# A two-block transformer kernel whose opening is put in another order: first weights before the rotary angles

**Trace summary.** One profiled execution on the slowest core, in us unless ns is written; L12 is line 12 of the kernel. 1 busy time (PEld: TensorE's weight loads), 2 busy tenths in 40 slices (PEclk: granted clock), 3 DMA queues, 4 the chain that ended last, 5 costly groups with the idle time before them and its releaser, 6 DMA issues. The chain is left out here.

```text
span 3051.1 us, 37429 instructions
## 1 busy us (share of the span) xinstructions
PE 2991.6 (98%) x13534; PEld 2431.6 (80%) x13534; DVE 1701.6 (56%) x2387; ACT 1110.1 (36%) x1724; POOL 314.9 (10%) x254
## 2 busy tenths in 40 slices
PE   7999999999999999999999999999999998989999
PEld 6888888778888887888888888888888775678887
DVE  6555565565655557555556455555546668463334
ACT  4222333562322234322232454232223545552223
POOL 1000200000200024000030000200003215500000
PEclk9999999999999999999999999999999999999999
DMA  5242222113323222432222212343222410122222
GB/s 184 90 150 97 90 90 90 58 58 111 145 97 138 97 86 87 151 138 102 88 100 97 82 39 78 110 145 138 97 94 79 167 69 29 42 70 97 96 97 82
DMA packets 86809, 301.58 MB, mean 99 GB/s; under 512 B 10272, under 2 KB 19616, under 8 KB 85536
## 3 DMA queue, kind: packets, MB, share of 16 engines
q1 hardware_dynamic: 86688, 300.02, 28.2%
HBM read 297.88 MB, written 2.10 MB: 98 GB/s over the span
## 5 line engine op out<-in xcount | busy, mean ns | idle before, releaser
L1134 PE MATMUL proj<-u_hi,w_hi 128*128 128x512 f32 x2616 | 1028.3, 393 | 28.2 <-DVE u_lo L1590 19.2
L1135 PE MATMUL proj<-u_lo,w_hi 128*128 128x512 f32 x2616 | 1020.3, 390 | 0.0
L1136 PE MATMUL proj<-u_hi,w_lo 128*128 128x512 f32 x2616 | 1020.3, 390 | 0.0
L1585 DVE TENSOR_TENSOR w_lo<-raw,w_hi 128x1024 fp32r<-128x1024 f32 (+4 forms) x567 | 658.2, 1164 | 493.7 <-ACT w_hi L657 484.3
L657 ACT ACTIVATE w_hi<-raw 128x1024 fp32r<-128x1024 f32 (+4 forms) x567 | 536.6, 955 | 340.7 <-PE proj L1136 219.1
L1134 PEld LDWEIGHTS proj<-u_hi,w_hi 128*128 128x128 f32 x2616 | 492.4, 188 | 140.3 <-issue 26.0
L1135 PEld LDWEIGHTS proj<-u_lo,w_hi 128*128 128x128 f32 x2616 | 492.6, 188 | 103.8 <-issue 2.9
L1136 PEld LDWEIGHTS proj<-u_hi,w_lo 128*128 128x128 f32 x2616 | 492.4, 188 | 103.1
L1134 PE MATMUL proj<-a_hi,w_hi 128*128 128x512 f32 x936 | 368.1, 393 | 3.1 <-DVE w_lo L1585 1.5
L1136 PE MATMUL proj<-a_hi,w_lo 128*128 128x512 f32 x936 | 364.8, 390 | 0.0
L1135 PE MATMUL proj<-a_lo,w_hi 128*128 128x512 f32 x936 | 364.5, 389 | 0.0
(11 more groups left out here) (459 smaller groups left out, 2905.7 us busy)
## 6 DMA issues: line engine op xcount, KB each, us to landing
raw<-in_ffn_gu SPq DMA_DIRECT2D x174, 512.0 KB, 3.2
raw<-in_in_w SPq DMA_DIRECT2D x68, 512.0 KB, 3.2
raw<-in_ffn_dn SPq DMA_DIRECT2D x64, 512.0 KB, 3.2
raw<-in_ff SPq DMA_DIRECT2D x64, 512.0 KB, 3.2
gate<-in_ada SPq DMA_DIRECT2D x8, 3072.0 KB, 11.5
raw<-in_ffn_dn SPq DMA_DIRECT2D x32, 384.0 KB, 3.0
raw<-in_in SPq DMA_DIRECT2D x18, 512.0 KB, 3.2
raw<-in_mla_out SPq DMA_DIRECT2D x16, 512.0 KB, 3.2
```

The lines of the kernel that those rows point to most:

```text
L1134: pe.matmul(out, w_h, x_h, start=first, stop=False)
L1135: pe.matmul(out, w_h, x_l, start=False, stop=False)
L1136: return pe.matmul(out, w_l, x_h, start=False, stop=last)
L1585: dve.tensor_tensor(wt(w_lo, slot, slot.tiles), wt(raw, slot, slot.tiles), wt(w_hi, slot, slot.tiles).bitcast(F32), ALU.subtract).then_inc ...
```

**Old kernel.**

| what | us |
|---|---|
| median of 3 runs (lowest to highest) | 3053.54 (3052.41 to 3055.01) |
| the profiled execution, its own time | 3052.88 |
| span of its trace | 3051.1 |
| TensorE (PE) busy in the span | 2991.6 (98%) |
| VectorE (DVE), ScalarE (ACT), GpSimd (POOL) busy | 1701.6, 1110.1, 314.9 |
| issue of the loads: positions, rotary constants, gain, first slot | 0.80, 1.26, 1.74, 2.20 |
| the eleven operations of the angles on VectorE | 4.85 to 12.14 |
| VectorE's first weight remainder begins | 12.07 |
| start to start of two matmuls, near 17 us and near 30 us | 0.42, 0.23 |
| first and last wait of TensorE for an operand's remainder | 16.18, 22.84 |
| a table load of ScalarE; its sine | 1.28; 0.63 |

**Computes.**

```python
def first_block(x, p, positions, ...):
    cos, sin = rope_tables(positions)          # used by the attention, far behind the opening
    h = x
    for i in range(DEPTH):                     # DEPTH = 2, x is 512 x 1024
        h = h + 0.5 * swiglu(rmsnorm(h, ffn1_norm[i]), ffn1_w_gu[i], ffn1_w_down[i])
        ...                                    # mixer: convolution and latent attention, merged
        h = h + 0.5 * swiglu(rmsnorm(h, ffn2_norm[i]), ffn2_w_gu[i], ffn2_w_down[i])
        ...                                    # a gated projection of p
    return rmsnorm(h, final_norm)

def swiglu(x, w_gu, w_down):                   # 1024 -> 2 x 2816 -> 1024
    g, u = jnp.split(x @ w_gu, 2, axis=-1)
    return (jax.nn.silu(g) * u) @ w_down

def reference(x, ...):
    x = first_block(x, ...)
    return second_block(x, ...)                # one more block, with attention of three kinds
```

**Modification.** The loads of the positions and rotary constants move behind those of the first slot and of `x`, into other buffers (`work(12)`, `work(13)`). VectorE's angles and ScalarE's sine move behind the first group's up slots; ScalarE rounds all eight operand tiles and slot 1, then squares, then rounds slot 2; VectorE takes slot 2's remainder right behind slot 1's. To that end the first turn of the up loop is peeled off. The first `stat` moves behind the second slot.

```diff
-def repeat(eng, s0, n, step, body):
+def repeat(eng, s0, n, step, body, peeled=False):
     m = n if same_ahead(s0, n, step) else n - 1
-    with eng.Fori(0, m) as it:
+    if peeled:
+        body(0)
+    with eng.Fori(1 if peeled else 0, m) as it:
         body(it)
...
 # SyncE
-            sp.dma_start(work(0).bitcast(I32), I["positions"].partition_broadcast(P)).then_inc(const_in, 16)
-            sp.dma_start(stat_t[:, 0:2], I["rope_consts"]).then_inc(const_in, 16)
             sp.dma_start(vec0, I["vec0"]).then_inc(vec0_in, 16)
             load(Slot(0, 0), I["first_slots"][0])
...
             sp.dma_start(col2[:, :], I["col2"]).then_inc(col2_in, 16)
+            sp.dma_start(work(12).bitcast(I32), I["positions"].partition_broadcast(P)).then_inc(const_in, 16)
+            sp.dma_start(stat_t[:, 0:2], I["rope_consts"]).then_inc(const_in, 16)
...
 # ScalarE
             for m in range(KD):
                 act.wait_ge(x_in[m // 2], 16)
                 prep_hi(0, m, vec0, None)
+            split_hi(Slot(0, 1))
+            for m in range(KD):
                 act.activation(sqs(m), h(m), ACT.Square).then_inc(sqs_ready, 1)
-            split_hi(Slot(0, 1))
-            act.wait_ge(pos_ready, 1)
-            act.activation(cs, work(0), ACT.Sin).then_inc(sin_ready, 1)
+            split_hi(Slot(0, 2))
...
-                            split_hi(Slot(layer, s0 + 2 * q + AHEAD, it, RING))
+                            if not (first and isinstance(it, int) and it + q == 0):
+                                split_hi(Slot(layer, s0 + 2 * q + AHEAD, it, RING))
...
-                    repeat(act, s0, ft // 2, RING, up)
+                    repeat(act, s0, ft // 2, RING, up, first)
+                    if first:
+                        act.wait_ge(pos_ready, 1)
+                        act.activation(cs, work(12), ACT.Sin).then_inc(sin_ready, 1)
                     if g == 0:
                         act.wait_ge(c_in, 16 * (no + 1))
                         act.activation(c_th, c_b, ACT.Tanh, scale=0.5).then_inc(c_tanh, 1)
...
 # TensorE
-                        first_u(norm_no(layer, e) - 1, Slot(layer, s0), sums_done(layer, 1) if f else sums_x(layer))
+                        n = norm_no(layer, e) - 1
+                        slot_mm(Slot(layer, s0), u_of, lambda k: pe.wait_ge(u_ready, n * KD + k + 1))
+                        if no:
+                            stat(n, sums_done(layer, 1) if f else sums_x(layer))
                         for j in range(1, RING):
                             slot_mm(Slot(layer, s0 + j), u_of)
+                            if no == 0 and j == 1:
+                                stat(n, sums_x(layer))
...
 # VectorE
-            (the eleven operations of the angles, on work(0) and work(1))
             split_lo(Slot(0, 0))
             for m in range(KD):
                 prep_lo(0, m, vec0)
             split_lo(Slot(0, 1))
+            split_lo(Slot(0, 2))
+            def angles():
+                (the same eleven operations, on work(12) and work(13))
...
-                            split_lo(Slot(layer, s0 + 2 * q + AHEAD, it, RING))
+                            if not (first and isinstance(it, int) and it + q == 0):
+                                split_lo(Slot(layer, s0 + 2 * q + AHEAD, it, RING))
...
-                    repeat(dve, s0, ft // 2, RING, up)
+                    repeat(dve, s0, ft // 2, RING, up, first)
+                    if first:
+                        angles()
                     if g < 2:
                         b = no * 2 + g
                         if g == 0:
                             dve.wait_ge(c_tanh, no + 1)
                             (silu of c)
```

More of the change, by code:

```diff
@@ L688, in ffn @@
                         rms(norm_no(layer, e) - 1)
+                    first = no == 0 and g == 0
                     def up(it):
@@ L1614, in _ @@
                     link(dve.memset(q_scale[rows_of(par), j:j + 1], -0.125 / slope(j, par)))
[L1615 to L1627, removed]
             split_lo(Slot(0, 0))
@@ L1631, in _ @@
             split_lo(Slot(0, 1))
+            split_lo(Slot(0, 2))
+            def angles():
+                dve.wait_ge(const_in, 32)
+                wa, wb = work(12), work(13)
+                link(dve.tensor_copy(wb, wa.bitcast(I32)))
+                link(dve.tensor_scalar(wa, wb, stat_t[:, 0:1], None, ALU.mult))
+                link(dve.tensor_scalar(wb, wa, 1.0 / TWO_PI, ROUND, ALU.mult, ALU.add))
+                link(dve.tensor_scalar(wb, wb, -ROUND, None, ALU.add))
+                for part in (PI_A, PI_B, PI_C):
+                    link(dve.scalar_tensor_tensor(wa, wb, -part, wa, ALU.mult, ALU.add))
+                link(dve.tensor_scalar(wa, wa, stat_t[:, 1:2], None, ALU.add))
+                link(dve.tensor_scalar(wb, wa, TWO_PI / 2, -TWO_PI, ALU.is_gt, ALU.mult))
+                link(dve.tensor_tensor(wa, wa, wb, ALU.add))
+                dve.tensor_scalar(wa, wa, float(np.float32(3.1415925)), -float(np.float32(3.1415925)), ALU.min, ALU.max)\
+                   .then_inc(pos_ready, 1)
             def ffn(layer, f, e):
```

**Effect.** About level: a run takes 0.19% more time than it did.

The changed kernel takes 3060.68 us (median of 20 runs, 3058.26 to 3066.16), the kernel before 3053.89 us in 20 runs beside them. The ratio is 1.0019, with a 95% interval of 1.0013 to 1.0026: some 6 us slower, where 1.5 us faster was forecast. The profiled execution took 3060.66 us, that of the kernel before 3052.88 us.

A forecast was written before the change was run, and what follows sets the result against it. TensorE, busy 2991.6 of 3051.1 us, was taken to bound the kernel. A gain of 6.2 us in the opening less a 4.7 us late stall left 1.5 us gained: 3052.0 us, range 3048.5 to 3056.0.

The forecast's parts named there:

- 6.2 us gained in the opening: At the fourth weight slot (slot 3): it starts near 31.5 us instead of 37.7, a gain of 6.2 us.
- the late wait: Third down slot, first group: 9.1 us more work before its remainder, ready 4.5 us early before; stall about 4.7 us.
- Start of TensorE: At the opening: TensorE starts near 8.0 us instead of 16.18, with angles moved, load earlier and remainders apart from GpSimd's sums.
- the start of the statistics matmul: In the opening: the matmul waits 1.6 us for GpSimd's sums and runs at 22.8 us instead of 25.74.
- the 1.2 us: GpSimd in the opening: seven sums at about 1.2 us from 13.9 us end near 22.8.
- The chain from the statistics matmul to slot 3: Opening: slot 3's remainder ends 8.6 us behind the matmul, TensorE arrives after 5.9; new wait 2.8 us.
- The forecast of no change beyond 0.2%: Whole kernel: time stays within 0.2% of the kernel before, chance 0.85.
- A slower kernel: Whole kernel: slower by over 0.2%, chance 0.05; the strongest way to it makes 3057 us.
- the lower clock behind both waits: After each of two stalls: a dozen matmuls go back to 0.42 us, costing 2.3 us a time.

**Why the prediction was wrong.**

The main cause of the slower kernel is the wait that the moved angles and sine make behind the up slots of the first group. VectorE's and ScalarE's chain there (6.2 us of angles, the sine, an exposed table load of 1.28 us, the tanh and silu of `c`, the remainder of the third down slot) ends 4.67 us after TensorE needs it. TensorE then works at its lower clock (granted 0.59 over the next 4 us), which makes that slot 1.7 us longer. With the angles and the sine left out the wait was gone and the kernel took 3055.37 us instead of 3060.68. With the sine alone moved behind the down slots the wait fell to 1.51 us, the clock stayed up, and it took 3055.89 us. The reordered opening was to pay for this and brought 0.8 us.

The forecast was 3052.0 us: 6.2 us gained in the opening, 4.7 lost in the late wait. Its steps, one by one:

- Start of TensorE (forecast 8.0 us, instead of 16.18): right, 7.99. With the angles out of VectorE's way and the first slot's load issued earlier, the first weight remainder begins at 5.96 us instead of 12.07, 6.1 us earlier. The other 2.1 us come from VectorE's first two operations, which no longer stand beside GpSimd's sums. The eight operand remainders at 0.68 us each then make the first slot shorter.
- Late wait of 4.7 us for the third down slot's remainder (9.1 us more work on a chain with 4.5 us of slack): right, 4.67. The traces show the chain 9.1 us longer and the slack at 4.35. The terms that the forecast names make 8.1 us (6.2 + 0.63 + 1.28); the missing 1.0 is the tanh (1.06 us), which before ran beside VectorE.
- Gain of 6.2 us in the opening: wrong, and this is the step that failed. The gain was 1.0 us at the start of slot 3 (the fourth weight slot) and 0.83 at the end of the up slots. The mis-sized term is the start of the statistics matmul, which waits for GpSimd's seven sums: forecast for 22.8 us, measured at 26.74. Seven sums of 1.2 us from 13.9 us on were assumed, which by itself makes 22.3. They took 10.62 us in all, 1.5 each, from 16.06 us on. So about 2.2 us are the late begin and 1.7 the longer sums.
- No row was given for the 1.2 us. Six sums took 10.23 us before the change, 1.7 each, beside VectorE's remainders, and 1.2 us amounts to letting them become that much faster without these. After the change VectorE was busy for 1.25 us of that time, and six still took 9.18.
- The late begin has another source: ScalarE finished the eight roundings at 11.67 us and waited 2.20 us for slot 1's weights, and the squares now stand behind slot 1's rounding. No run tested this part by itself.
- The chain from the statistics matmul to slot 3 was forecast at 8.7 us and took 9.84: at the lower clock behind its wait of 4.72 us the matmul's two passes took 2.08 us instead of 1.02.
- That the sums held the opening is shown by leaving six of the seven out: the statistics matmul started at 21.95 us and slot 3 at 30.73, against a forecast of 31.5, and the kernel took 3056.08 us. With the sine moved as well it took 3050.53 us, ratio to before 0.9990 (0.9981 to 0.9999). That kernel lacks six sums, so no complete kernel faster than before has been shown.
- Squaring each tile right behind its rounding, as before the change, was no cure. The remainders then took 1.63 us each beside GpSimd's sums, slot 3 came at 37.54 us instead of 36.58, and the kernel took 3062.40 us.
- The forecast of no change beyond 0.2% (85 in 100) rested on one gain and one loss of nearly one size. A slower kernel got 5 in 100, with the lower clock behind both waits, at 2.3 us a time, as the strongest way to it. Both drops came. The first cost some 1.1 us, the two passes; the slow matmuls behind them were hidden, as slot 3 still waited 0.91 us for its remainder. The second cost 1.7 us.

The sum that the traces bear, at the third down slot: -0.8 us from the opening, 4.8 later by the wait and what surrounds it (first matmul at 123.18 us instead of 119.17), and +1.7 for the slow matmuls are the 5.7 us measured there. The profiled executions differ by 7.8 us, the medians by 6.8. Between the profiled executions some 0.4 us of the rest come in small steps up to 2530 us, 0.4 near 2630, and 1.3 near 2695 us, where the kernel after stays at the lower clock longer than the kernel before. Why it does was not tested. Behind the third down slot the eight traces (the two kernels and six edits) last between 2926.3 us (the kernel before) and 2932.8 us (one sum, and the sine moved), so these last two microseconds are not shown to belong to the change.

In the traces VectorE's operand remainders take 0.68 us each without GpSimd's sums and 1.63 beside them, and six of the sums 9.2 us without the remainders and 10.0 beside them. On this the page "SBUF — State Buffer" of the Trainium skill says, under "SBUF: two separate sides", that a VectorE operation with two inputs in SBUF and a GpSimd operation that reads SBUF lock each other out for whole instructions. The trace agrees with it: beside each other the two go at nearly the same pace, 1.63 us a remainder and 1.67 us a sum.

**What to carry to other kernels.**

Work that is moved off the opening lands in another place of an in-order queue. Before it is moved, add its whole length, table loads included, to the chain that it will stand in, with what ran beside that chain and now runs behind it, and compare that with the slack of that chain (here 4.4 us of slack against 9.1 us of work). Where an engine must wait for a late result, put that operation behind everything that others wait for: moving only the sine, and nothing of the angles, gave back 4.8 us. An earlier start counts only as far as the next thing that the same engine waits for; here GpSimd's seven sums took 10.6 us with VectorE mostly idle and 11.5 beside it, and TensorE ran into them.

**What the runs showed of the hardware.**

- The same wait of 2.27 us in front of slot 3 was followed by nine matmuls in 3.5 us at a granted clock of 0.54 in one kernel, and by 18 in 4.0 us at 1.00 in another; in two more it was 0.61 and 0.66 over the next 4 us. A wait of 1.51 us left the clock at 1.00, waits of 4.67 and 4.72 us were followed by 0.59 and 0.50. So the wait of 2.27 us had a price that differed with one and the same length, 0 or some 1.5 us.
- An addition in place of 128x512 numbers on GpSimd takes about 1.5 us from start to start in a chain of six even with VectorE idle for most of it (9.18 us for six), against 0.69 us for an operation of that size on VectorE.
- ScalarE went on 0.01 us behind its table load (118.19 + 1.28, next instruction at 119.48): the load costs its own 1.28 us here and no more.
